# The adaLN scale and shift of the first normalisation, formed in two halves of the features

## The chip, the cores and the metric

The kernel runs on one core of one Trainium2 chip. The metric is the device time of one execution in microseconds (us). Before the change three runs gave 1685.36, 1688.07 and 1688.49 us; the median is 1688.07 us.

## The reference, cut to what matters

One layer on x of 1024 tokens by 1024 features. The change lies in what comes ahead of the first projection:

```
mod = silu(c) @ ada_w + ada_b                  # (1024) @ (1024, 6144)
sh1, sc1, gt1, sh2, sc2, gt2 = split(mod, 6)
h    = rmsnorm(x, pre_mix_g) * (1 + sc1) + sh1
proj = h @ w_in
q_r, k_r, v_r, g_r, q_s, k_s, v_s, a_r, a_s = split(proj)
```

Behind it stand retention, stick-breaking attention, the gated merge, the output projection and a squared-ReLU MLP with its own adaLN. None of these is edited, apart from a shifted count on one semaphore.

## The kernel before, in words

All matrix products are float32 split into a high and a low part (fp32r), so that each product is three passes: high by high, low by high, high by low. Weights stream from memory in pieces of 1024 columns through two slots of `raw`. ScalarE makes the high part of the first pieces (`piece_high`, L1518), GpSimd the low part (L724).

The opening (the first 54 us) does this. SyncE's queue issues, in this order: small vectors, weight piece 0, rows of x for four token tiles, then `ada`, then piece 1, then the other four token tiles of x. `ada` holds the columns of `ada_w` for scale and shift: 16 slices of 128 partitions by 1024 columns (512 KB each, 8 MB in all), slice n = 8 v + k being the k-th block of 128 rows of vector v (v = 0 scale, v = 1 shift). They go into the sixteen slots of `ada_s`, which occupies the same memory as `a_hi` and `a_lo`, the split activations that are written afterwards.

The product silu(c) @ `ada` is shared out. VectorE forms, for each vector, a running sum over seven of the eight slices (slice times a scalar per partition plus the sum so far, L2132 and L2135). TensorE then adds up the 128 partitions: `ada_columns` runs eight float32 matmuls with one moving column (a vector of ones), each with another block of 128 columns as its stationary operand; the trace records each of these eight as two, so that one slice is x16. The slices in `ADA_PE` go to TensorE directly, with silu(c) as the moving column. Its order is written out by hand: slice 2, the transposes of the first six of the eight feature chunks of tokens 0 to 511 (`x_transposed`, L1003, four per chunk), `ada_summed(0)`, slice 10, `keep_busy(36)`, `ada_summed(1)`, `keep_busy(12)`. `keep_busy` (L1033) transposes data whose result nobody reads.

When both vectors stand in PSUM, VectorE adds biases and gains (`scale1`, `shift1`, L2142 to L2144) and raises `ada_ev` by 2. From there a pipeline runs over the eight chunks of 128 features: ScalarE scales and shifts a chunk in PSUM (`scale_x`, L1538), VectorE splits it into `a_hi` and `a_lo` (`split_x`, L2151 and L2153), and TensorE multiplies it into the first two output tiles (`stick_tile(0)` and `stick_tile(1)`, six matmuls of 512 columns per chunk, L1044 to L1046). Behind the scalings of chunks 2 to 5 ScalarE squares the token tiles 4 to 7 (`square_x`, L1527), and behind chunk 7 it takes their root (`root_x(1)`, L1531, with a table load). VectorE inverts the root, scales these four token tiles (L2160), and only then TensorE can transpose chunks 8 to 10, which are the same features of tokens 512 to 1023. VectorE's `low(0)` and `low(1)` (L2167) stand behind that scaling in its queue, and the first scores of the attention wait for them.

GpSimd makes no low part of piece 1 until `ada_ev` is 2; SyncE's load of the next weight piece waits for GpSimd.

Of the kernel before, what the change touches and what calls it, by code (L numbers as in the profile page):

```python
# [8 lines left out]
P = 128  # L9
D = 1024  # L10
S = 1024
T = S // P
KC = D // P
HALF = 512
# [42 lines left out]
ADA_V = 8  # L57
# [8 lines left out]
C_C, C_PREMIX, C_PREFFN, C_ADAB, C_GN = 0, 8, 16, 24, 72  # L66
# [36 lines left out]

CHUNKS_AFTER = {1: (8, 9, 10), 2: (11, 12, 13), 3: (14, 15)}

ADA_PE = (2, 10)
ADA_RING = 3
ADA_ORDER = (1, 0, 2, 4, 3, 5)
TT = ((0, 0), (1, 0), (0, 1), (1, 1))
# [118 lines left out]
def build_block(nc, x, wstream, ada, ada_rows, smalls, pos, ident, maskd, dprime, adab, postg, out, m1_dram, mods, x2_dram, ops, aops):  # L228
    f32, f32r, bf16, i32 = mybir.dt.float32, mybir.dt.float32r, mybir.dt.bfloat16, mybir.dt.int32
    ALU, ACT = mybir.AluOpType, mybir.ActivationFunctionType  # L230
    ds = bass.ds
    ctx = ExitStack()
    with ctx:
# [3 lines left out]
        def sb(name, shape, dt, c=ctx):  # L237
            return c.enter_context(nc.sbuf_tensor(name, shape, dt))
# [23 lines left out]
            ah_f = sb("ah_f", [P, KC, S], f32, c)  # L262
            al_f = sb("al_f", [P, KC, S], f32, c)
        with ExitStack() as c:
            ada_s = sb("ada_s", [P, 2 * ADA_V, D], f32, c)
        with ExitStack() as c:
            hid = sb("hid", [P, 4, S], f32, c)
            w2 = sb("w2", [P, 4, RAW], f32, c)
# [112 lines left out]

        def chunk_bank(u):

            return ps[:, 2 + u % 6 if u < 8 else 4 + (u - 8) % 3, :]

        def x_slot(i):

            return xs[:, (i + 4) % T, :]
# [72 lines left out]
        def _(sp):  # L461
# [11 lines left out]

            def ada_load(n, lo, hi):

                sp.dma_start(ada_s[:, lo:hi, :], ada[lo:hi, :, :].rearrange("k p n -> p k n")).then_inc(ada_in[n], 16)

            sp.dma_start(sm[:, :], smalls[:, :]).then_inc(smalls_in, 16)
            sp.dma_start(pos_i[:, :], pos[:, :]).then_inc(smalls_in, 16)
# [223 lines left out]
        def _(pool):  # L703
# [14 lines left out]
            for n in range(PC_GATE + 2):  # L718
                for h in range(2):
                    part = slice(h * RAW, (h + 1) * RAW)  # L720
                    pool.wait_ge(stick_whi, 2 * n + h + 1)
                    if n == 1 and h == 0:
                        pool.wait_ge(ada_ev, 2)
                    nc.gpsimd.tensor_tensor(w_lo[:, n % 2, part], raw[:, h, :], w_hi[:, n % 2, part].bitcast(f32),  # L724
                                            ALU.subtract).then_inc(w_split, 2)
            for j, free in ((2, 4), (3, 8), (4, 16), (5, 20)):
# [224 lines left out]
        def _(pe):  # L951
# [41 lines left out]
            def x_transposed(u):  # L993

                th, c = divmod(u, KC)
                if u in (0, 8):
                    pe.wait_ge(n1_x, 4 * (th + 1))
                if u in (6, 7):
                    pe.wait_ge(n1_split, 2 * (u - 5))
                if u >= 11:  # L1000
                    pe.wait_ge(n1_split, 2 * (u - 2))
                for q in range(4):
                    last = nc.tensor.transpose(chunk_bank(u)[:, q * P:(q + 1) * P],  # L1003
                                               x_slot(4 * th + q)[:, c * P:(c + 1) * P], id_f[:, :])
                last.then_inc(n1_tr, 1)

            def ada_columns(v, rows_, vector, start, stop):

                for c in range(KC):
                    last = nc.tensor.matmul(ps[:, 0, v * KC + c:v * KC + c + 1], rows_[:, c * P:(c + 1) * P], vector,  # L1010
                                            start=(start and c == 0), stop=stop, skip_group_check=True)
                return last

            def ada_slice(n):

                v, k = divmod(n, ADA_V)
                if n == 2:
                    pe.wait_ge(c_ready, 2)
                pe.wait_ge(ada_in[n // 2 if n < 15 else 8], 16)
                return ada_columns(v, ada_s[:, n, :], silu_c[:, k:k + 1], n == 2, False)  # L1020

            def ada_summed(v):

                pe.wait_ge(ada_sum, 7 if v == 0 else 14)
                return ada_columns(v, sg[:, v, :, :].rearrange("p h n -> p (h n)"), ones[:, 0:1], False, True)

            ada_slice(2)
            for u in range(6):
                x_transposed(u)
            def keep_busy(n):  # L1030

                for q in range(n):
                    nc.tensor.transpose(ps[:, 1, q % 4 * P:(q % 4 + 1) * P], x_slot(q % 4)[:, 0:P], id_f[:, :])  # L1033

            ada_summed(0)
            ada_slice(10)
            keep_busy(36)
            ada_summed(1).then_inc(ada_mm, 1)
            keep_busy(12)


            def passes(outp, hi, lo, r_hi_, r_lo_, start, stop, skip=False):
# [89 lines left out]
                     lambda k: tuple(a[:, k, th * HALF:(th + 1) * HALF] for a in (a_hi, a_lo)), KC)  # L1132

            for k in range(KC):
                pe.wait_ge(n1_split, 2 * (k + 1))
                stick_tile(0, k, k + 1)
                stick_tile(1, k, k + 1)
                if k < 2:
                    x_transposed(6 + k)
            for u in CHUNKS_AFTER[1]:  # L1140
                x_transposed(u)
            for U in range(ALL_UNITS + 2):
# [15 lines left out]
            def ada_row(v):  # L1158

                pe.wait_ge(ada_acc, 8 * v + 8)  # L1160
                if v == 3:
                    pe.wait_ge(ada_ev, 2 + 2 * v)
                for hv in range(2):
                    last = nc.tensor.matmul(ada_bank(v, hv), ones[:, 0:1], acc[:, v, hv, :], start=True, stop=True)
                last.then_inc(ada_mm, 1)

            for g in range(GATE_G):
                ea, ev = EA_GATE + 8 * g, EV_GATE + 8 * g
                n = PC_GATE + 3 * g
# [337 lines left out]
        def _(act):  # L1507
# [7 lines left out]
            def piece_high(n, h):  # L1515

                act.wait_ge(raw_full[h], 16 * (n + 1))
                nc.scalar.activation(w_hi[:, n % 2, h * RAW:(h + 1) * RAW], raw[:, h, :], ACT.Copy).then_inc(stick_whi, 1)  # L1518
# [4 lines left out]
            def square_x(i):  # L1523

                if i in (0, 2) or i >= 4:
                    act.wait_ge(x_rows_in[i // 2 if i < 4 else i - 2], 16)
                own(nc.scalar.activation(sq[:, :], x_slot(i), ACT.Square, scale=D ** -0.5, accum_out=tiny[:, i:i + 1]))  # L1527
# [19 lines left out]
            act.wait_ge(ang_ready, 2)  # L1547
            nc.scalar.activation(sinT[:, :, :], ang[:, :, :], ACT.Sin).then_inc(trig_done, 1)
            nc.scalar.activation(cosT[:, :, :], angk[:, :, :], ACT.Sin, bias=tiny[:, 90:91], scale=-1.0).then_inc(trig_done, 1)
            piece_high(1, 0)  # L1550
            piece_high(1, 1)
            act.wait_ge(ada_ev, 2)
            for u in range(KC):
                scale_x(u)
                if 2 <= u < 6:
                    square_x(u + 2)
            root_x(1)


# [71 lines left out]

            def row_out(v):

                act.wait_ge(ada_mm, 1 + v + 1)
                for hv in range(2):
                    nc.scalar.activation(acc[0:1, v, hv, :], ada_bank(v, hv), ACT.Copy).then_inc(ada_ev, 1)
                act.wait_ge(ada_ev, 2 + 2 * v + 2)
                act.dma_start(mods[v:v + 1, :], acc[0:1, v, :, :].rearrange("p a n -> p (a n)")).then_inc(mods_out, 16)

            for g in range(GATE_G):  # L1640
# [443 lines left out]
        def _(dve):  # L2084
# [34 lines left out]
            def recip_x(th):  # L2119

                dve.wait_ge(n1_root, th + 1)
                V.reciprocal(tiny[:, 24 + 4 * th:28 + 4 * th], tiny[:, 16 + 4 * th:20 + 4 * th]).then_inc(n1_recip, 1)

            done = 0
            for n in range(2 * ADA_V):
                if n in ADA_PE:
                    continue
                v, k = divmod(n, ADA_V)
                sums = sg[:, v, :, :].rearrange("p h n -> p (h n)")
                dve.wait_ge(ada_in[n // 2 if n < 15 else 8], 16)  # L2130
                if k == 0:
                    last = V.tensor_scalar(sums, ada_s[:, n, :], silu_c[:, k:k + 1], None, ALU.mult)  # L2132
                else:
                    dve.wait_ge(ada_sum, done)
                    last = V.scalar_tensor_tensor(sums, ada_s[:, n, :], silu_c[:, k:k + 1], sums, ALU.mult, ALU.add)  # L2135
                last.then_inc(ada_sum, 1)
                done += 1
                if n == 1:
                    recip_x(0)

            dve.wait_ge(ada_mm, 1)
            own(V.tensor_tensor(scale1[:, :], ps[:, 0, 0:KC], sm[:, C_ADAB + 8:C_ADAB + 16], ALU.add))  # L2142
            V.scalar_tensor_tensor(scale1[:, :], scale1[:, :], 1.0, sm[:, C_PREMIX:C_PREMIX + KC], ALU.add, ALU.mult).then_inc(ada_ev, 1)
            V.tensor_tensor(shift1[:, :], ps[:, 0, KC:2 * KC], sm[:, C_ADAB:C_ADAB + 8], ALU.add).then_inc(ada_ev, 1)  # L2144

            def split_x(u):

                th, c = divmod(u, KC)
                cols = slice(th * HALF, (th + 1) * HALF)
                dve.wait_ge(n1_sc, u + 1)  # L2150
                V.tensor_copy(a_hi[:, c, cols], chunk_bank(u)).then_inc(n1_split, 1)  # L2151
                dve.wait_ge(n1_split, 2 * u + 1)
                V.tensor_tensor(a_lo[:, c, cols], chunk_bank(u), a_hi[:, c, cols].bitcast(f32), ALU.subtract).then_inc(n1_split, 1)  # L2153

            for u in range(KC):
                split_x(u)
            recip_x(1)
            dve.wait_ge(n1_recip, 2)
# [722 lines left out]
```

## Time and profile before

The profiled execution took 1687.58 us; the span from its first to its last instruction is 1685.7 us, at a mean granted TensorE clock of 0.996.

| engine | busy us | share of the span |
|---|---|---|
| TensorE (PE) | 1642.1 | 97% |
| TensorE weight loads (PEld, beside PE) | 1363.4 | 81% |
| VectorE (DVE) | 1089.7 | 65% |
| GpSimd (POOL) | 764.0 | 45% |
| ScalarE (ACT) | 679.2 | 40% |

Busy time is summed over instructions, registers and semaphores left out. A row of the timeline gives the start, the length from the first to the last instruction of a merged group, the engine, the source line, the operation, what it writes and reads, and its count; in square brackets stands the idle time ahead of it and what ended that. A group that is cut by the edge of a window shows only the part inside.

### The profile page before, as it was taken

The numbers are of one execution on the slowest core, as the hardware profiler recorded it, in microseconds if no ns is written. First come the engines' busy times: TensorE is split into PE (matmuls) and PEld (weight loads), VectorE is DVE, ScalarE is ACT, GpSimd is POOL, SyncE is SP. The second block draws the span as 40 slices with busy tenths as digits, with TensorE's granted clock in tenths as the row PEclk, the third lists the DMA queues.
The fourth block names the chain that finished last, engine by engine and source line by source line (L and its number), as shares of the span: only waits on it lengthen the run. The fifth ranks groups of instructions, "written<-read, shape, count | busy, mean of one in ns | idle before, by whom it ended". The sixth has DMA issues, their size and how long they took to land.

```text
span 1685.7 us, 25037 instructions
## 1 busy us (share of the span) xinstructions
PE 1642.1 (97%) x9632; PEld 1363.4 (81%) x9632; DVE 1089.7 (65%) x1374; ACT 679.2 (40%) x1152; POOL 764.0 (45%) x313
## 2 busy tenths in 40 slices
PE   5999999999999999999899999998999999999998
PEld 5887877776989898988688998787888888888876
DVE  6788788767649484855136267799574838383736
ACT  5566666301224343424201166335343443535352
POOL 2011111245535353535534832763758584858550
PEclk9999999999999999999999999999999999999999
DMA  9012121286755251435411554637675665748272
GB/s 355 25 59 93 39 79 61 87 312 214 265 225 205 100 229 39 165 116 188 183 38 51 175 176 159 228 113 283 228 301 207 254 250 198 309 151 352 89 294 100
DMA packets 65400, 294.66 MB, mean 175 GB/s; under 512 B 8084, under 2 KB 8980, under 8 KB 54680
## 3 DMA queue, kind: packets, MB, share of 16 engines
q1 hardware_dynamic: 53264, 264.86, 41.8%
q10 hardware_dynamic: 12040, 28.47, 4.6%
q8 instruction: 66, 1.08, 0.3%
q14 instruction: 30, 0.25, 0.0%
HBM read 257.64 MB, written 35.67 MB: 174 GB/s over the span
## 4 chain that ended last, share of the span: by engine, by line
PE 77%; DVE 11%; DMA 4%; issue 3%; ACT 3%; POOL 1%; SPq 0%; POOLq 0%; DVEq 0%; ACTq 0%
PE ps L1044 6%; PE ps L1046 6%; PE ps L1045 6%; PE ps L1395 6%; PE ps L1397 6%; PE ps L1396 6%; PE ps L958 5%; PE ps L959 5%; PE ps L1440 4%; PE ps L960 4%; PE ps L1439 4%; PE ps L1438 4%; DMA ada_r<-ada_rows 2%; PE ps L1248 2%; DVE acc L2264 2%
## 5 line engine op out<-in xcount | busy, mean ns | idle before, releaser
L1395 PE MATMUL ps<-w_hi,f_hi 128*128 128x512 f32 x440 | 174.8, 397 | 4.9 <-issue 3.0
L1397 PE MATMUL ps<-w_hi,f_lo 128*128 128x512 f32 x440 | 174.4, 396 | 0.0
L1396 PE MATMUL ps<-w_lo,f_hi 128*128 128x512 f32 x440 | 174.4, 396 | 0.0
L724 POOL TENSOR_TENSOR w_lo<-raw,w_hi 128x1024 fp32r<-128x1024 f32 x16 | 41.8, 2621 | 229.0 <-ACT w_hi L1518 202.5
L811 POOL TENSOR_TENSOR w_lo<-w,w_hi 128x1024 fp32r<-128x1024 f32 x34 | 85.0, 2504 | 110.2 <-ACT w_hi L1957 65.1
L1440 PE MATMUL ps<-ring,w_hi 128*128 128x512 f32 x336 | 134.0, 399 | 0.0
L1439 PE MATMUL ps<-ring,w_lo 128*128 128x512 f32 x336 | 132.4, 394 | 0.0
L1438 PE MATMUL ps<-ring,w_hi 128*128 128x512 f32 x336 | 131.7, 392 | 0.0
L711 POOL TENSOR_TENSOR w_hi<-raw,zero 128x1024 fp32r<-128x1024 f32 x26 | 54.0, 2076 | 156.9 <-DMA raw<-wstream 69.9
L2223 DVE TENSOR_TENSOR_SCAN uu<-uu 128x512 f32<-128x512 f32 (+7 forms) x96 | 100.0, 1083 | 37.5 <-ACT uu L1611 37.5
L2687 DVE TENSOR_TENSOR hid<-hid,ps 128x512 f32<-128x512 f32 x48 | 32.7, 683 | 131.3 <-PE ps L1440 131.3
L741 POOL TENSOR_TENSOR w_lo<-raw,w_hi 128x1024 fp32r<-128x1024 f32 x24 | 60.0, 2505 | 115.2 <-ACT w_hi L1665 114.6
L2717 DVE TENSOR_TENSOR m<-m,ps 128x512 f32<-128x512 f32 x160 | 100.3, 679 | 16.8 <-PE ps L1397 16.1
L958 PE MATMUL ps<-r_hi,w_hi 128*128 128x512 f32 x256 | 102.2, 399 | 6.1 <-issue 6.1
L1395 PEld LDWEIGHTS ps<-w_hi,f_hi 128*128 128x128 f32 x440 | 82.8, 188 | 26.9 <-issue 7.1
L811 POOL TENSOR_TENSOR w_lo<-w1s,w_hi 128x1024 fp32r<-128x1024 f32 x35 | 89.3, 2553 | 29.2 <-ACT w_hi L1957 29.2
L959 PE MATMUL ps<-r_lo,w_hi 128*128 128x512 f32 x256 | 102.3, 400 | 0.0
L960 PE MATMUL ps<-r_hi,w_lo 128*128 128x512 f32 x256 | 101.7, 397 | 0.0
L1044 PE MATMUL ps<-a_hi,w_hi 128*128 128x512 f32 x240 | 98.3, 410 | 1.4 <-DVE a_lo L2153 1.4
L1397 PEld LDWEIGHTS ps<-w_hi,f_lo 128*128 128x128 f32 x440 | 82.9, 188 | 20.2
L1396 PEld LDWEIGHTS ps<-w_lo,f_hi 128*128 128x128 f32 x440 | 82.9, 188 | 19.9
L1046 PE MATMUL ps<-a_hi,w_lo 128*128 128x512 f32 x240 | 94.7, 395 | 0.0
(329 smaller groups left out, 4838.0 us busy)
## 6 DMA issues: line engine op xcount, KB each, us to landing
ring<-ops SPq DMA_DIRECT2D x42, 2048.0 KB, 8.9
raw<-wstream SPq DMA_DIRECT2D x98, 512.0 KB, 3.4
ada_r<-ada_rows SPq DMA_DIRECT2D x32, 512.0 KB, 5.0
extra<-aops SPq DMA_DIRECT2D x16, 1024.0 KB, 7.6
w<-wstream SPq DMA_DIRECT2D x32, 512.0 KB, 3.4
r_lo<-aops SPq DMA_DIRECT2D x10, 1024.0 KB, 5.6
r_hi<-aops SPq DMA_DIRECT2D x10, 1024.0 KB, 8.3
aops<-as_r ACTq DMA_DIRECT2D x16, 512.0 KB, 3.4
```

The source lines that it names most:

```text
L811: return nc.gpsimd.tensor_tensor(out_, in0, in1, op)
L958: nc.tensor.matmul(outp, lh, rh, start=(k == 0), stop=False)
L959: nc.tensor.matmul(outp, lh, rl, start=False, stop=False)
L960: last = nc.tensor.matmul(outp, ll, rh, start=False, stop=(k == chunks - 1))
L1044: nc.tensor.matmul(outp, hi, r_hi_, start=start, stop=False, skip_group_check=skip)
L1046: return nc.tensor.matmul(outp, lo, r_hi_, start=False, stop=stop, skip_group_check=skip)
L1395: nc.tensor.matmul(bank, fh, wh, start=start, stop=False, skip_group_check=skip)
L1396: nc.tensor.matmul(bank, fh, wl, start=False, stop=False, skip_group_check=skip)
L1397: return nc.tensor.matmul(bank, fl, wh, start=False, stop=stop, skip_group_check=skip)
L1438: nc.tensor.matmul(banks[:, m, :], wh, xh, start=(start and k == 0), stop=False, skip_group_check=not start)
L1439: nc.tensor.matmul(banks[:, m, :], wl, xh, start=False, stop=False, skip_group_check=not start)
L1440: last = nc.tensor.matmul(banks[:, m, :], wh, xl, start=False, stop=(k == 3), skip_group_check=not start)
```

## The change: what it does

The host cuts `ada` by halves of the features: slice n = 8 h + k now holds, for half h of the features, 512 columns of scale beside 512 columns of shift. The slices still number sixteen, with the same bytes and the same order of loading. The second eight go four slots further back in `ada_s` (`ada_at`), so that the split chunks 0 to 3 can be written while they are still in use. The result columns move from PSUM bank 0 to bank 7, the first eight chunk banks become four, and `keep_busy` writes bank 6.

- TensorE takes slices 2, 10, 12 and 14 (before: 2 and 10); VectorE keeps seven slices of the first half and five of the second.
- TensorE's order is: slice 2, the transposes of chunks 0 to 3, `keep_busy(16)`, `ada_summed(0)`, `keep_busy(24)`; then in the loop over chunks: chunks 0 to 3 multiplied, each followed by the transposes of chunk k + 4; then, ahead of chunk 4, slices 10, 12 and 14, `ada_summed(1)`, `keep_busy(12)`; then chunks 4 to 7.
- VectorE's order is: slices 0 to 8 of its share, `modulation(0)` (scale and shift of the first half), slice 9, `split_x` of chunks 0 to 3, slices 11, 13 and 15, `modulation(1)`, `split_x` of chunks 4 to 7.
- ScalarE scales chunks 0 to 3 after `modulation(0)`, then makes the high parts of weight piece 1 (before: ahead of all scaling), then scales chunks 4 to 7 with one squared token tile behind each.
- GpSimd's low part of piece 1 waits for `ada_ev` 4 instead of 2; later waits on `ada_ev` and `ada_mm` count two and one more.

```
-ADA_PE = (2, 10)
+ADA_PE = (2, 10, 12, 14)
+ADA_SUMS = (7, 12)
...
                     if n == 1 and h == 0:
-                        pool.wait_ge(ada_ev, 2)
+                        pool.wait_ge(ada_ev, 4)
...
             ada_slice(2)
-            for u in range(6):
+            for u in range(4):
                 x_transposed(u)
-            ada_summed(0)
-            ada_slice(10)
-            keep_busy(36)
-            ada_summed(1).then_inc(ada_mm, 1)
-            keep_busy(12)
+            keep_busy(16)
+            ada_summed(0).then_inc(ada_mm, 1)
+            keep_busy(24)
...
             for k in range(KC):
+                if k == 4:
+                    for n in ADA_PE[1:]:
+                        ada_slice(n)
+                    ada_summed(1).then_inc(ada_mm, 1)
+                    keep_busy(12)
                 pe.wait_ge(n1_split, 2 * (k + 1))
                 stick_tile(0, k, k + 1)
                 stick_tile(1, k, k + 1)
-                if k < 2:
-                    x_transposed(6 + k)
+                if k < 4:
+                    x_transposed(4 + k)
...
+            act.wait_ge(ada_ev, 2)
+            for u in range(4):
+                scale_x(u)
             piece_high(1, 0)
             piece_high(1, 1)
-            act.wait_ge(ada_ev, 2)
-            for u in range(KC):
+            act.wait_ge(ada_ev, 4)
+            for u in range(4, KC):
                 scale_x(u)
-                if 2 <= u < 6:
-                    square_x(u + 2)
+                square_x(u)
             root_x(1)
...
+            def modulation(v):
+                cs = slice(4 * v, 4 * v + 4)
+                dve.wait_ge(ada_mm, v + 1)
+                own(V.tensor_tensor(scale1[:, cs], ps[:, 7, 4 * v:4 * v + 4], sm[:, C_ADAB + 8 + 4 * v:C_ADAB + 12 + 4 * v], ALU.add))
+                V.scalar_tensor_tensor(scale1[:, cs], scale1[:, cs], 1.0, sm[:, C_PREMIX + 4 * v:C_PREMIX + 4 * v + 4], ALU.add, ALU.mult).then_inc(ada_ev, 1)
+                V.tensor_tensor(shift1[:, cs], ps[:, 7, KC + 4 * v:KC + 4 * v + 4], sm[:, C_ADAB + 4 * v:C_ADAB + 4 * v + 4], ALU.add).then_inc(ada_ev, 1)
...
+                if n == ADA_V:
+                    modulation(0)
+                if n == ADA_V + 1:
+                    for u in range(4):
+                        split_x(u)
+
+            modulation(1)
+            for u in range(4, KC):
                 split_x(u)
```

## Rows read from the trace of the kernel before

**Rows 1.** Waits of TensorE over the span: us in total, times, longest.
```profile
PE ps L1010 <- DMA ada_s<-ada: 17.5, 1, 17.5
...
PE ps L1044 <- DVE a_lo L2153: 1.4, 1, 1.4
...
PE ps L1003 <- DVE xs L2160: 0.6, 1, 0.6
```

**Rows 2.** Chain of waits, 10 to 60 us: start, length, what held it.
```profile
26.89 3.80 PE ps L1010 x32
...
53.71 1.53 PE ps L1003 x12
```

**Rows 3.** Timeline of TensorE, 17 to 41 us.
```profile
17.49 3.54 PE L1010 MATMUL ps<-silu_c,ada_s 128*128 128x1 f32 x16 [17.49 <-DMA ada_s<-ada]
21.50 5.38 PE L1003 MATMUL ps<-id_f,xs 128*128 128x128 f32 x24 [0.47 <-ACT xs L1546]
26.68 2.22 PE L1010 MATMUL ps<-ones,sg 128*128 128x1 f32 x16
...
36.18 1.84 PE L1010 MATMUL ps<-ones,sg 128*128 128x1 f32 x16
37.89 1.51 PE L1033 MATMUL ps<-id_f,xs 128*128 128x128 f32 x12
```

**Rows 4.** Stretches: length, busy time by engine, granted clock, DMA share, GB/s.
```profile
21.50:26.70 5.20, 5.20 (x25) 5.20 (x26) 4.89 (x5) 2.07 (x3) 0.00 (x0) 1.00 1.03 410
26.70:30.90 4.20, 4.20 (x36) 4.20 (x36) 2.75 (x3) 0.00 (x0) 0.00 (x0) 1.00 1.03 410
30.90:34.30 3.40, 3.40 (x18) 3.40 (x17) 3.15 (x3) 0.28 (x1) 0.00 (x0) 0.50 1.04 411
34.30:39.40 5.10, 5.10 (x47) 4.86 (x45) 1.77 (x5) 2.70 (x4) 0.72 (x1) 1.00 1.01 399
```

**Rows 5.** Timeline of VectorE, slices 7 and 15.
```profile
24.12 1.29 DVE L2135 SCALAR_TENSOR_TENSOR sg<-ada_s,silu_c,sg 128x1024 f32<-128x1024 f32 x1
...
34.36 1.28 DVE L2135 SCALAR_TENSOR_TENSOR sg<-ada_s,silu_c,sg 128x1024 f32<-128x1024 f32 x1
```

**Rows 6.** Timeline of all engines, 38 to 44 us, modulation and first chunks.
```profile
38.06 0.17 DVE L2142 TENSOR_TENSOR scale<-ps,sm 128x8 f32<-128x8 f32 x1 [2.42 <-PE ps L1010]
...
38.54 2.09 ACT L1538 ACTIVATE ps<-ps,shift,scale 128x512 f32<-128x512 f32 x3 [0.96 <-DVE shift L2144]
...
39.33 0.69 DVE L2151 CAST a_hi<-ps 128x512 fp32r<-128x512 f32 x1 [0.82 <-ACT ps L1538]
...
40.66 0.68 DVE L2151 CAST a_hi<-ps 128x512 fp32r<-128x512 f32 x1
...
40.80 0.50 PE L1044 MATMUL ps<-a_hi,w_hi 128*128 128x512 f32 x1 [1.40 <-DVE a_lo L2153]
...
41.73 0.75 ACT L1538 ACTIVATE ps<-ps,shift,scale 128x512 f32<-128x512 f32 x1
...
42.65 0.48 PE L1044 MATMUL ps<-a_hi,w_hi 128*128 128x512 f32 x1
...
43.58 0.75 ACT L1538 ACTIVATE ps<-ps,shift,scale 128x512 f32<-128x512 f32 x1
```

**Rows 7.** Timeline of ScalarE and VectorE, 47 to 60 us, the second token half.
```profile
48.71 1.28 ACT L1531 ACT_TABLE_LOAD   x1
...
50.92 2.74 DVE L2160 TENSOR_SCALAR xs<-xs,tiny 128x1024 f32<-128x1024 f32 x4
...
53.58 1.28 DVE L2167 SCALAR_TENSOR_TENSOR qk_lo<-ps,qk_hi 128x512 fp32r<-128x512 f32 x2
```

**Rows 8.** Timeline of GpSimd, 30 to 120 us.
```profile
38.68 4.71 POOL L724 TENSOR_TENSOR w_lo<-raw,w_hi 128x1024 fp32r<-128x1024 f32 x2 [26.53 <-DVE shift L2144]
86.25 5.28 POOL L724 TENSOR_TENSOR w_lo<-raw,w_hi 128x1024 fp32r<-128x1024 f32 x2 [42.86 <-ACT w_hi L1518]
```

**Rows 9.** The page: chain that ended last, share of the span by line.
```profile
PE ps L1044 6%; PE ps L1046 6%; PE ps L1045 6%; PE ps L1395 6%; PE ps L1397 6%; PE ps L1396 6%; PE ps L958 5%; PE ps L959 5%; PE ps L1440 4%; PE ps L960 4%; PE ps L1439 4%; PE ps L1438 4%; DMA ada_r<-ada_rows 2%; PE ps L1248 2%; DVE acc L2264 2%
```

More of the change, by code:

```diff
@@ L264, in build_block @@
         with ExitStack() as c:
-            ada_s = sb("ada_s", [P, 2 * ADA_V, D], f32, c)
+            ada_s = sb("ada_s", [P, 2 * ADA_V + 4, D], f32, c)
         with ExitStack() as c:
@@ L382, in chunk_bank, with ada_at @@
         def chunk_bank(u):
-            return ps[:, 2 + u % 6 if u < 8 else 4 + (u - 8) % 3, :]
+            return ps[:, 2 + u % 4 if u < 8 else 4 + (u - 8) % 3, :]
+        def ada_at(n):
+            return n if n < ADA_V else n + 4
         def x_slot(i):
@@ L474, in ada_load @@
             def ada_load(n, lo, hi):
-                sp.dma_start(ada_s[:, lo:hi, :], ada[lo:hi, :, :].rearrange("k p n -> p k n")).then_inc(ada_in[n], 16)
+                sp.dma_start(ada_s[:, ada_at(lo):ada_at(lo) + hi - lo, :], ada[lo:hi, :, :].rearrange("k p n -> p k n")).then_inc(ada_in[n], 16)
             sp.dma_start(sm[:, :], smalls[:, :]).then_inc(smalls_in, 16)
@@ L997, in x_transposed @@
                     pe.wait_ge(n1_x, 4 * (th + 1))
-                if u in (6, 7):
-                    pe.wait_ge(n1_split, 2 * (u - 5))
+                if 4 <= u < KC:
+                    pe.wait_ge(n1_split, 2 * (u - 3))
                 if u >= 11:
@@ L1009, in ada_columns @@
                 for c in range(KC):
-                    last = nc.tensor.matmul(ps[:, 0, v * KC + c:v * KC + c + 1], rows_[:, c * P:(c + 1) * P], vector,
+                    at = KC * (c // 4) + 4 * v + c % 4
+                    last = nc.tensor.matmul(ps[:, 7, at:at + 1], rows_[:, c * P:(c + 1) * P], vector,
                                             start=(start and c == 0), stop=stop, skip_group_check=True)
@@ L1019, in ada_slice @@
                 pe.wait_ge(ada_in[n // 2 if n < 15 else 8], 16)
-                return ada_columns(v, ada_s[:, n, :], silu_c[:, k:k + 1], n == 2, False)
+                return ada_columns(v, ada_s[:, ada_at(n), :], silu_c[:, k:k + 1], n == 2, False)
             def ada_summed(v):
-                pe.wait_ge(ada_sum, 7 if v == 0 else 14)
+                pe.wait_ge(ada_sum, ADA_SUMS[v])
                 return ada_columns(v, sg[:, v, :, :].rearrange("p h n -> p (h n)"), ones[:, 0:1], False, True)
-            ada_slice(2)
-            for u in range(6):
-                x_transposed(u)
             def keep_busy(n):
                 for q in range(n):
-                    nc.tensor.transpose(ps[:, 1, q % 4 * P:(q % 4 + 1) * P], x_slot(q % 4)[:, 0:P], id_f[:, :])
-            ada_summed(0)
-            ada_slice(10)
-            keep_busy(36)
-            ada_summed(1).then_inc(ada_mm, 1)
-            keep_busy(12)
+                    nc.tensor.transpose(ps[:, 6, q % 4 * P:(q % 4 + 1) * P], x_slot(q % 4)[:, 0:P], id_f[:, :])
+            ada_slice(2)
+            for u in range(4):
+                x_transposed(u)
+            keep_busy(16)
+            ada_summed(0).then_inc(ada_mm, 1)
+            keep_busy(24)
             def passes(outp, hi, lo, r_hi_, r_lo_, start, stop, skip=False):
@@ L1161, in ada_row @@
                 if v == 3:
-                    pe.wait_ge(ada_ev, 2 + 2 * v)
+                    pe.wait_ge(ada_ev, 4 + 2 * v)
                 for hv in range(2):
@@ L1632, in row_out @@
             def row_out(v):
-                act.wait_ge(ada_mm, 1 + v + 1)
+                act.wait_ge(ada_mm, 2 + v + 1)
                 for hv in range(2):
                     nc.scalar.activation(acc[0:1, v, hv, :], ada_bank(v, hv), ACT.Copy).then_inc(ada_ev, 1)
-                act.wait_ge(ada_ev, 2 + 2 * v + 2)
+                act.wait_ge(ada_ev, 4 + 2 * v + 2)
                 act.dma_start(mods[v:v + 1, :], acc[0:1, v, :, :].rearrange("p a n -> p (a n)")).then_inc(mods_out, 16)
@@ L2122, in recip_x, with split_x @@
                 V.reciprocal(tiny[:, 24 + 4 * th:28 + 4 * th], tiny[:, 16 + 4 * th:20 + 4 * th]).then_inc(n1_recip, 1)
+            def split_x(u):
+                th, c = divmod(u, KC)
+                cols = slice(th * HALF, (th + 1) * HALF)
+                dve.wait_ge(n1_sc, u + 1)
+                V.tensor_copy(a_hi[:, c, cols], chunk_bank(u)).then_inc(n1_split, 1)
+                dve.wait_ge(n1_split, 2 * u + 1)
+                V.tensor_tensor(a_lo[:, c, cols], chunk_bank(u), a_hi[:, c, cols].bitcast(f32), ALU.subtract).then_inc(n1_split, 1)
+            def modulation(v):
[4 more added lines that the diff above has]
+                V.tensor_tensor(shift1[:, cs], ps[:, 7, KC + 4 * v:KC + 4 * v + 4], sm[:, C_ADAB + 4 * v:C_ADAB + 4 * v + 4], ALU.add).then_inc(ada_ev, 1)
             done = 0
@@ L2131, in _ @@
                 if k == 0:
-                    last = V.tensor_scalar(sums, ada_s[:, n, :], silu_c[:, k:k + 1], None, ALU.mult)
+                    last = V.tensor_scalar(sums, ada_s[:, ada_at(n), :], silu_c[:, k:k + 1], None, ALU.mult)
                 else:
                     dve.wait_ge(ada_sum, done)
-                    last = V.scalar_tensor_tensor(sums, ada_s[:, n, :], silu_c[:, k:k + 1], sums, ALU.mult, ALU.add)
+                    last = V.scalar_tensor_tensor(sums, ada_s[:, ada_at(n), :], silu_c[:, k:k + 1], sums, ALU.mult, ALU.add)
                 last.then_inc(ada_sum, 1)
@@ L2139, in _ @@
                     recip_x(0)
[L2141 to L2155, printed above, removed]
+                if n == ADA_V:
[5 more added lines that the diff above has]
+            for u in range(4, KC):
                 split_x(u)
@@ L2858 @@
         "wstream": weight_pieces(*(A(w)[0] for w in (w_in, w_ret_branch, w_sb_branch, w_out, w_ff1, w_ff2))),
-        "ada": np.concatenate([aw[v] for v in ADA_ORDER[:2]]),
+        "ada": np.concatenate([np.concatenate([aw[v][:, :, h * HALF:(h + 1) * HALF] for v in ADA_ORDER[:2]], axis=2) for h in range(2)]),
         "ada_rows": np.concatenate([aw[v][:, :, h * HALF:(h + 1) * HALF].reshape(4, 2, P, HALF).transpose(0, 2, 1, 3).reshape(4, P, RAW)
```

## The prediction

> **What bounds the kernel now.** I read the waits of TensorE first, then the chain of waits through the opening, then the timelines of that stretch, then the clock by stretches. TensorE is busy for 97% of the span, and its list of waits holds only three that belong to the opening [rows 1]: 17.5 us until the first slice of `ada`, 1.4 us at the first product, and 0.6 us at chunk 8, where it waits for the second token half. From chunk 8 on it hardly waits for anybody, so what the change does to the start of that transpose, 53.71 us [rows 2], is what it does to the end of the kernel. The question is when that transpose starts.
>
> In the kernel before, the path to it is this. VectorE ends the last slice at 34.36 + 1.28 = 35.64 us [rows 5]. TensorE is still in its filler transposes and adds up the partitions from 36.18 to 38.02 us [rows 3]. VectorE starts the modulation at 38.06 us, ScalarE scales chunk 0 at 38.54 us, the first product follows at 40.80 us [rows 6]. The eight scalings with four squares run to 48.71 us, when the table for the root is loaded; the scaled tokens and chunk 8 follow 5.00 us after that [rows 2, 7]. So I call E the moment when the last partition sum ends: 38.02 us before. Chunk 8 starts 15.69 us after E.
>
> **The change part by part.**
>
> *First half, up to its modulation.* The loads keep bytes and order, so slice 7 is summed at 24.12 + 1.29 = 25.41 us as before [rows 5]. TensorE gets there later. From 21.50 us it transposes 16 blocks of four chunks and 16 fillers, 32 in all, where 24 took 5.38 us, 0.224 each [rows 3]. The 12 fillers at 37.89 us took 1.51 us, 0.126 each, so the earlier ones ran at the lower of the two rates (1.2 instead of 2.4 GHz), although the column of the granted clock shows 1.00 there [rows 4]. The 16 column matmuls behind them took 2.22 us against 1.84 us at 36.18 us [rows 3], so the rate rose inside them, some 0.7 us in (three records at 0.22, thirteen at 0.12), at about 27.4 us. The 32 transposes then end at about 28.1 us (at the low rate throughout 28.7 us), `ada_summed(0)` takes 1.84 us to 29.95 us, and the modulation runs from 30.0 to 30.5 us as at 38.06 to 38.54 us [rows 6].
>
> *First product.* ScalarE scales chunk 0 by 31.2 us. VectorE has slice 9 first, 1.28 us, to 31.8 us; then high and low part of chunk 0, as from 39.33 us to the product at 40.80 us [rows 6], 1.47 us: TensorE starts at 33.3 us, 7.5 us sooner than before. The 24 fillers (3.0 us at 0.126, up to 5.4 us at 0.224) end at 33.0 to 35.3 us; I take nothing for them, since the stretch ahead holds 1.8 us of column matmuls among transposes and not 4 us of them, and keep up to 2 us for the range.
>
> *Chunks 0 to 3.* Chunk plus transposes took 40.80 to 42.65 us, 1.85 us [rows 6]. VectorE delivers a chunk each 1.33 us (39.33 to 40.66), so TensorE sets the pace: 4 x 1.85 = 7.4 us, to 40.7 us. Beside it VectorE ends its splits at 31.8 + 4 x 1.33 = 37.1 us and slices 11, 13 and 15 at about 41.3 us.
>
> *Ahead of chunk 4.* Here stands work that the kernel before had in TensorE's idle time or not at all on it: slices 10, 12 and 14 are 48 records, and 32 such records took 3.80 us in the chain [rows 2], 0.119 each: 5.7 us. `ada_summed(1)` adds 1.84 us. All its slices had landed and its sums were ready (41.3 us), so nothing is waited for, but the instructions stand in TensorE's order between chunk 3 and chunk 4 and nothing covers them. At the full rate E = 40.7 + 5.7 + 1.84 = 48.25 us, 10.2 us later than before.
>
> *The clock.* The stretches show a fall to 0.50 from 30.9 to 34.3 us, with TensorE busy all the time; what it had done ahead, for 4.2 us from 26.7 us, was 32 records of one-column matmuls, and what it did until the rate returned was transposes [rows 4]. The change puts 64 such records in a row. If the clock falls again 4.2 us into them, at 44.9 us, 35 are done; the other 29 take 0.22 us each as at 17.49 us (3.54 us for 16 [rows 3]), 6.4 instead of 3.4 us. I take these 3.0 us: E = 51.25 us, 13.2 us late. The bounds: nothing, and up to 5.2 us with a fall already 1.5 us into them.
>
> *Behind E.* Modulation and first scaling cost the same 0.5 us. Then four scalings with four squares, not eight with four: ScalarE's round of one of each is 1.85 us (41.73 to 43.58 [rows 6]), so 4 x 1.85 = 7.4 us against 48.71 - 38.54 = 10.17 us: 2.8 us gained. From the table load to chunk 8 the same 5.0 us. The products of chunks 4 to 7 end some 3.2 us ahead of chunk 8, so twelve fillers at the half rate (2.7 us) and one or two chunks at it hide there.
>
> *What else moves.* GpSimd's low part of piece 1 starts about 13 us later, at 52 us, and takes 4.71 us; the third output tile, behind the transposes of chunks 8 to 10, is the first to need it, and GpSimd's next work was at 86.25 us, awaited from ScalarE [rows 8]. SyncE's load of piece 2 behind it moves as much and has the same slack. ScalarE's high parts of piece 1 come behind chunk 3 in a gap. Slots, banks and the host's layout cost nothing: no load, copy or wait is added by them. VectorE's two slices fewer buy nothing, since TensorE is later than VectorE.
>
> *Sum.* E + 13.2 us, less 2.8 us: chunk 8 starts 10.4 us later, near 64.1 us. Against the profiled execution of 1687.58 us that is 1698.0 us. The median of the runs shown is 1688.07 us, 0.5 us above the profiled one, which I leave in the range.
>
> The Trainium skill ("TensorE: Matmul & The Clock Gate", section "Back-to-back issue gap") lists about 60 cycles for a moving operand of up to 64 columns, with an issue floor near 25 ns. By that the 64 records would take an estimated 1.6 us instead of 7.5 us and E would come at 42.3 us, a loss of only some 1.5 us in all. The rows of this trace, 0.115 to 0.119 us per record with a fresh weight load each, decide against it.
>
> **The rivals.**
>
> *The clock stays up.* TensorE is never idle from 33.3 us to E, and in 34.3 to 39.4 us, with 16 column records and transposes around them, the clock stayed at 1.00 [rows 4]. Then the 3.0 us are not paid: +7.4 us, 1695.0 us. Against it stands the stretch from 30.9 us, which was half rate without any idle time ahead of it. The Trainium skill (the same page, section "What's actually happening") has the half rate as the state after an idle window; read so, a busy TensorE would keep its clock.
>
> *The clock falls twice.* The 24 fillers run at the half rate too, the first product starts at 34.4 to 35.3 us, and everything behind it moves with it: 1.1 to 2 us on top, about 1700 us. For it: the fall at 30.9 us came just where the new fillers stand. Against it: they follow fewer column records.
>
> *The delay is swallowed.* Place: the later stretch in which the loads of `ada_rows` stand on the chain (2% of the span [rows 9], some 34 us). If these loads were timed from the opening and not from the attention, a later attention would find them already there, and as far as 10 us of that wait went away the kernel would be no slower: 1687 to 1690 us, and below 1687.6 us from the point where the wait that goes exceeds the delay. Against it: SyncE waits for ScalarE's last store in the attention before it issues them, and TensorE's own list shows no wait there.
>
> *The head start survives.* If chunk 8 were not decided by the second half, the 7.5 us gained at the first product would stand, 1680 us. That needs E below 40.8 us, the point from which it decides; TensorE only reaches the column matmuls at 40.7 us, so they would have to cost nothing.
>
> **How the numbers follow.** The forecast (+10.4 us) 0.5, clock stays 0.22, clock falls twice 0.2, swallowed or cheap columns 0.06, head start 0.02. The predicted time is that of the forecast, 1698.0 us. The range goes from 1692.5 us (columns or squares cheaper than the rows by a third of the loss) to 1702 us (both falls, and 0.5 to 2 us for the offset of the runs and a half-rate start of the attention). A difference within 0.2%, 3.4 us, can't be told from none. Slower by more than that 0.93, within it 0.04, faster 0.03.
>
> **What would show it.** First product at 33 to 35 us. Then, between the fourth and the fifth chunk's products, 64 records of L1010 in a row, 7.5 us at 1.00 or 10.5 us with a stretch at 0.50. The table load for the root near 59 us instead of 48.71 us, chunk 8 near 64 us instead of 53.71 us, a wait of about 3 us of TensorE for the scaled tokens ahead of it, and from there the timeline of before, moved by one and the same amount. The prediction is wrong if chunk 8 starts before 57 us, if the columns between chunks 3 and 4 overlap other work, or if the offset at chunk 8 isn't found again at the end.

## The result and the profile after

The changed kernel took 1697.52 us (median of four runs, 1696.7 to 1698.78) against 1687.59 us for the kernel before in the same comparison: a ratio of 1.0061, 95% interval 1.0044 to 1.0079, so it is slower by 7.4 to 13.3 us. The profiled execution took 1697.01 us, its span is 1695.2 us (before 1685.7 us).

The timeline of TensorE in the changed kernel, 17 to 70 us, answers to [rows 3] and to the first product in [rows 6]. L1016 are the one-column matmuls, L1036 the fillers, L1048 the products:

```profile
28.50 1.84 PE L1016 MATMUL ps<-ones,sg 128*128 128x1 f32 x16
30.20 2.82 PE L1036 MATMUL ps<-id_f,xs 128*128 128x128 f32 x24
33.38 0.50 PE L1048 MATMUL ps<-a_hi,w_hi 128*128 128x512 f32 x1 [0.36 <-DVE a_lo L2142]
...
40.85 6.30 PE L1016 MATMUL ps<-silu_c,ada_s 128*128 128x1 f32 x48
47.01 3.55 PE L1016 MATMUL ps<-ones,sg 128*128 128x1 f32 x16
50.42 2.80 PE L1036 MATMUL ps<-id_f,xs 128*128 128x128 f32 x12
53.32 0.80 PE L1048 MATMUL ps<-a_hi,w_hi 128*128 128x512 f32 x1
```

The first product is there at 33.38 us, 7.4 us sooner than before. Then the four chunks run until 40.85 us, and from there 64 records of one-column matmuls stand in a row until 50.56 us: this is E, 12.5 us later than the 38.02 us of before. The last sum's 16 records took 3.55 us, not 1.84 us.

The stretches of the changed kernel (length, busy time of PE, PEld, DVE, ACT and POOL, granted clock, DMA share, GB/s), as [rows 4]:

```profile
40.80:45.40 4.60, 4.60 (x43) 4.60 (x41) 0.91 (x1) 0.00 (x0) 0.00 (x0) 0.97 0.01 4
45.40:50.60 5.20, 5.20 (x26) 5.20 (x26) 0.00 (x1) 0.00 (x0) 0.00 (x0) 0.50 0.00 0
50.60:55.40 4.80, 4.70 (x17) 3.91 (x17) 3.16 (x7) 4.27 (x7) 4.20 (x2) 0.50 0.16 44
55.40:60.50 5.10, 4.97 (x20) 3.35 (x19) 3.16 (x6) 5.04 (x9) 0.51 (x1) 1.00 0.51 169
60.50:63.00 2.50, 0.03 (x1) 0.00 (x0) 2.50 (x5) 0.62 (x2) 0.00 (x0) 1.00 0.00 0
63.09:66.50 3.41, 3.41 (x31) 3.17 (x32) 3.04 (x5) 2.70 (x4) 0.00 (x0) 1.00 0.00 0
```

Between 40.8 and 50.6 us nobody else works: VectorE has 0.91 us left and ScalarE and GpSimd have none. TensorE is busy all the time, and the clock falls to half about 4.5 us into the columns. It stays there through the fillers and the first products of chunk 4, and is back at 1.00 ahead of chunk 8 and behind it.

The end of the opening, from the timeline of all engines, 58 to 66 us, answers to [rows 7] and to chunk 8 in [rows 2]:

```profile
58.45 1.28 ACT L1540 ACT_TABLE_LOAD   x1
...
60.29 2.74 DVE L2180 TENSOR_SCALAR xs<-xs,tiny 128x1024 f32<-128x1024 f32 x4
...
63.09 1.53 PE L1008 MATMUL ps<-id_f,xs 128*128 128x128 f32 x12 [2.56 <-DVE xs L2180]
```

Chunk 8 starts at 63.09 instead of 53.71 us, 9.4 us late, and TensorE has waited 2.56 us for the scaled tokens. To see whether this lateness reaches the end, a marker far behind the opening is of use: the loads of `ada_rows`, which SyncE issues behind the attention. Of the kernel before and of the changed one, the line that issues them (shortest, median and longest issue in ns, first and last start in us):

```profile
L498 SPq DMA_DIRECT2D ada_r<-ada_rows x32: 327/328/538, 299.4 to 421.5; - x32
```

```profile
L503 SPq DMA_DIRECT2D ada_r<-ada_rows x32: 327/328/1202, 308.7 to 430.5; - x32
```

From chunk 8 to the first of these loads it is 299.4 - 53.71 = 245.7 us before and 308.7 - 63.09 = 245.6 us after; from there to the end of the span 1386.3 and 1386.5 us. The whole difference is made in the first 63 us and is handed on. Behind the marker the offset drifts by about 1 us and comes back: the 32 transposes of `fs_f` (L1348 before, L1357 after) start at 1040.2 us before and at 1050.6 us after, 10.4 us later, while the spans differ by 9.5 us. So the end agrees with chunk 8 to about 1 us, and not to a tenth.

### The profile page after: what moved, and what is told of

It is laid out like the page before. It is cut to its first block, busy times and chain, and to the rows that moved or that the text cites. A ratio compares the mean times of both kernels' runs of the same rounds, so it can differ in the third digit from the quotient of the medians.

```text
span 1695.2 us, 25108 instructions
## 1 busy us (share of the span) xinstructions
PE 1650.4 (97%) x9668; PEld 1370.8 (81%) x9668; DVE 1077.4 (64%) x1375; ACT 678.0 (40%) x1152; POOL 763.0 (45%) x313
## 4 chain that ended last, share of the span: by engine, by line
PE 77%; DVE 10%; DMA 5%; ACT 3%; issue 2%; POOL 2%; SPq 0%; POOLq 0%; DVEq 0%; ACTq 0%
PE ps L1048 6%; PE ps L1404 6%; PE ps L1406 6%; PE ps L1405 6%; PE ps L1050 6%; PE ps L1049 6%; PE ps L963 5%; PE ps L964 5%; PE ps L1449 4%; PE ps L965 4%; PE ps L1448 4%; PE ps L1447 4%; DMA ada_r<-ada_rows 2%; PE ps L1257 2%; PE ps L1101 2%
## 5 line engine op out<-in xcount | busy, mean ns | idle before, releaser
L1048 PE MATMUL ps<-a_hi,w_hi 128*128 128x512 f32 x240 | 99.1, 413 | 0.6 <-DVE a_lo L2142 0.4
L1049 PE MATMUL ps<-a_lo,w_hi 128*128 128x512 f32 x240 | 95.1, 396 | 0.0
```

The source lines that it names most:

```text
L1048: nc.tensor.matmul(outp, hi, r_hi_, start=start, stop=False, skip_group_check=skip)
L1049: nc.tensor.matmul(outp, hi, r_lo_, start=False, stop=False, skip_group_check=skip)
```

## The experiments

The table gathers the readings of the traces, in us: first product, E (end of the second half's partition sum), chunk 8, first load of `ada_rows`. The ratios are to the kernel before, in the same comparison. Its median there was 1687.59 us beside the changed kernel, 1688.25 us beside the next four rows and 1686.93 us beside the last three, so times of different groups are compared by their ratios. The intervals of four variants (transposes instead, slices between chunks, root early, wait filled) overlap that of the changed kernel; what one edit is worth is therefore read from the traces, one execution of each kernel.

| kernel | first product | E | chunk 8 | marker | marker less chunk 8 | median | ratio (95%) |
|---|---|---|---|---|---|---|---|
| before | 40.80 | 38.02 | 53.71 | 299.4 | 245.7 | 1687.59 | 1 |
| changed | 33.38 | 50.56 | 63.09 | 308.7 | 245.6 | 1697.52 | 1.0061 (1.0044 to 1.0079) |
| slices left out | 31.94 | 42.28 | 54.81 | 301.8 | 247.0 | 1692.02 | 1.0020 (1.0010 to 1.0029) |
| transposes instead | 31.39 | 45.93 | 58.44 | 305.6 | 247.2 | 1694.93 | 1.0041 (1.0027 to 1.0055) |
| slices between chunks | 32.48 | 47.11 | 59.65 | 306.8 | 247.2 | 1695.85 | 1.0042 (1.0025 to 1.0059) |
| root early | 33.02 | 50.63 | 59.62 | 305.2 | 245.6 | 1693.81 | 1.0035 (1.0023 to 1.0046) |
| between and early | 33.66 | 48.33 | 56.80 | 302.5 | 245.7 | 1690.20 | 1.0015 (1.0006 to 1.0024) |
| wait filled | 31.70 | 46.35 | 58.87 | 304.5 | 245.6 | 1693.99 | 1.0035 (1.0021 to 1.0048) |
| rebalanced | 31.79 | 43.62 | 52.09 | 297.9 | 245.8 | 1687.26 | 1.0002 (0.9993 to 1.0012) |

The first product wanders between 31.4 and 33.7 us, for two reasons that the traces show: the first slice of `ada` is there at 17.4 to 18.4 us, and the clock first rises at another moment in each run, so that the 16 fillers ahead of the first sum take 1.91 to 3.21 us in the kernels that share this first part. So E is best read as a distance from the first product: 17.2 us in the changed kernel.

**The slices left out.**

```
                 if k == 4:
-                    for n in ADA_PE[1:]:
-                        ada_slice(n)
                     ada_summed(1).then_inc(ada_mm, 1)
```

> Slices 10, 12 and 14 of ada are left out altogether (their part of the second half's scale and shift is missing); all else as changed. Theory (the loss is what stands in TensorE's order between chunks 3 and 4): the partition sum then waits for VectorE's last slice, 41.7 us, and ends at 43.6 instead of 50.6 us; the clock stays at 1.00; chunk 8 starts 7 us sooner, near 56.1 instead of 63.1 us, about 1690.5 us against 1697.5 us. Rival A (the loss is the squares and the root, which the change puts behind the last scalings): chunk 8 moves by less than 2 us. Rival B (the loss was the clock alone): chunk 8 moves by 2 to 3 us.

The timeline of TensorE in this kernel, 22 to 66 us:

```profile
40.33 1.95 PE L1016 MATMUL ps<-ones,sg 128*128 128x1 f32 x16 [0.77 <-DVE sg L2161]
...
54.81 1.54 PE L1008 MATMUL ps<-id_f,xs 128*128 128x128 f32 x12 [2.54 <-DVE xs L2178]
```

The sum now waits 0.77 us for VectorE and ends 10.3 us after the first product, 6.8 us sooner than in the changed kernel. Chunk 8 comes 8.3 us sooner: those 6.8 us, and 1.4 us from an earlier first product. Rivals A and B allowed 2 and 3 us and fall. The columns in TensorE's order are the largest part of the loss, 6.8 of 9.4 us at chunk 8. The time is 1.5 us above what was expected, though, and chunk 8 was even 1.3 us sooner than expected. From chunk 8 to the end of the span this kernel takes 1635.9 us against 1632.1 us in the changed one. Of these 3.8 us, 1.4 us lie ahead of the marker. The other 2.4 us lie behind it, 2.0 us of them between the first and the last load of `ada_rows` (301.8 to 425.6 us against 308.7 to 430.5 us); what causes these no run shows. The stretches of this kernel:

```profile
42.00:45.00 3.00, 2.58 (x15) 2.17 (x14) 1.78 (x5) 2.19 (x4) 2.08 (x1) 0.59 0.00 0
52.20:54.80 2.60, 0.06 (x1) 0.00 (x0) 2.60 (x5) 0.65 (x2) 0.00 (x0) 1.00 0.00 0
54.80:57.00 2.20, 2.19 (x18) 2.01 (x18) 1.84 (x3) 1.50 (x3) 0.00 (x0) 0.82 0.00 0
57.00:60.00 3.00, 3.00 (x18) 2.89 (x17) 2.92 (x5) 2.66 (x6) 0.00 (x0) 0.56 0.02 5
```

The clock fell twice. The fall behind the sum, in the first row, contradicts the expected 1.00, but is hidden: TensorE waits for the scaled tokens in the second row anyway. The fall behind chunk 8, in the last two rows, is not hidden. None of the theories had it; it is taken up below.

**Transposes in the place of the columns.**

```
-                    for n in ADA_PE[1:]:
-                        ada_slice(n)
+                    keep_busy(48)
```

> The 48 column records of slices 10, 12 and 14 are replaced by 48 filler transposes, which take as long at the full rate (0.117 us each); the slices' part is missing from the second half's scale and shift. Theory: the clock stays at 1.00, the partition sum ends near 48.4 instead of 50.6 us, chunk 8 starts near 60.9 us, about 1695.3 us: the fall of the clock cost 2.2 us and no more. Rival A (any such length of TensorE work drops the clock): 63 us again, 1697.5 us. Rival B (the clock was most of the loss): chunk 8 below 57 us.

```profile
38.84 5.40 PE L1036 MATMUL ps<-id_f,xs 128*128 128x128 f32 x48
44.09 1.84 PE L1016 MATMUL ps<-ones,sg 128*128 128x1 f32 x16
...
58.44 2.56 PE L1008 MATMUL ps<-id_f,xs 128*128 128x128 f32 x12 [2.53 <-DVE xs L2179]
```

These rows are from its timeline of TensorE. With transposes the clock stays up (first stretch below), and E comes 14.5 us after the first product instead of 17.2 us. So the half rate is worth 2.6 us in the changed kernel (2.2 us were expected), and the other 4 us of the columns' price is plain order. Rival A, a fall for any TensorE work of that length, falls, and so does rival B.

The last row holds the second surprise at its clearest: the 12 transposes of chunk 8 took 2.56 us, where the changed kernel has 1.53 us. Its stretches:

```profile
38.84:44.10 5.26, 5.26 (x51) 5.26 (x50) 0.88 (x1) 0.00 (x0) 0.00 (x0) 1.00 0.10 40
55.90:58.40 2.50, 0.01 (x1) 0.00 (x0) 2.50 (x5) 0.60 (x1) 0.00 (x0) 1.00 0.00 0
58.40:61.80 3.40, 3.36 (x19) 2.91 (x20) 2.83 (x5) 2.25 (x3) 0.00 (x0) 0.55 0.00 0
```

TensorE is idle for 2.5 us ahead of chunk 8, and the attention starts at the half rate.

**The slices between the chunks.**

```
-                    for n in ADA_PE[1:]:
-                        ada_slice(n)
...
                     x_transposed(4 + k)
+                if k < 3:
+                    ada_slice(ADA_PE[1 + k])
```

> Slices 10, 12 and 14 are taken one each behind chunks 0, 1 and 2 instead of in a row behind chunk 3; nothing is left out. Theory: the same work of TensorE, so the sum ends near 48.4 us, if products of 512 columns between the slices keep the clock at 1.00; chunk 8 near 60.9 us, about 1695.3 us. Rival (the clock falls for single-column records wherever they stand): the products of chunks 1 to 3 run at half rate too and chunk 8 starts at 64 to 67 us, 1698 to 1701 us.

Its timeline of TensorE:

```profile
34.41 1.84 PE L1016 MATMUL ps<-silu_c,ada_s 128*128 128x1 f32 x16
38.03 1.84 PE L1016 MATMUL ps<-silu_c,ada_s 128*128 128x1 f32 x16
41.65 1.84 PE L1016 MATMUL ps<-silu_c,ada_s 128*128 128x1 f32 x16
45.27 1.84 PE L1016 MATMUL ps<-ones,sg 128*128 128x1 f32 x16
...
59.65 2.33 PE L1008 MATMUL ps<-id_f,xs 128*128 128x128 f32 x12 [2.54 <-DVE xs L2180]
```

Two stretches of it, around the slices and from chunk 8 on:

```profile
32.50:47.10 14.60, 14.60 (x105) 13.34 (x106) 7.55 (x9) 2.33 (x3) 0.00 (x0) 1.00 0.49 194
59.60:63.00 3.40, 3.35 (x21) 2.91 (x21) 3.03 (x5) 2.47 (x4) 0.00 (x0) 0.59 0.00 0
```

Each slice runs at the full rate, and E is 14.6 us behind the first product: the same 64 records cost 2.6 us less when products stand between them. The rival falls. The time fell by less than chunk 8 moved, for the same reason as above: 247.2 us from chunk 8 to the marker instead of 245.6 us.

**Squares, root and scaling of the second token half ahead of the second modulation.**

```
-            act.wait_ge(ada_ev, 4)
-            for u in range(4, KC):
-                scale_x(u)
-                square_x(u)
+            for i in range(4, T):
+                square_x(i)
             root_x(1)
+            act.wait_ge(ada_ev, 4)
+            for u in range(4, KC):
+                scale_x(u)
...
+            recip_x(1)
+            ...
             modulation(1)
             for u in range(4, KC):
                 split_x(u)
-            recip_x(1)
-            ...
```

> ScalarE squares token tiles 4 to 7 and takes their root ahead of its wait for the second modulation, and VectorE scales these tiles ahead of the second modulation; nothing else is changed. Theory: the partition sum still ends near 50.6 us; behind it only TensorE's four chunks remain, so that chunk 8 starts right behind chunk 7, near 60.0 instead of 63.1 us, about 1694.5 us. Rival (the tail of squares and root is the main loss): 1688 to 1690 us. Rival (the squares in the gap hold VectorE or ScalarE up): no gain, 1697 us or more.

```profile
40.48 6.74 PE L1016 MATMUL ps<-silu_c,ada_s 128*128 128x1 f32 x48
47.08 3.55 PE L1016 MATMUL ps<-ones,sg 128*128 128x1 f32 x16
...
59.62 1.47 PE L1008 MATMUL ps<-id_f,xs 128*128 128x128 f32 x12
```

E stays where it was, although the first product came 0.4 us sooner: the row of 64 records took 10.2 us here and 9.7 us in the changed kernel, so the size of the half rate's price varies from run to run. Chunk 8 follows E by 9.0 us instead of 12.5 us: its row of the timeline has no wait in brackets any more. So the tail of squares, root and scaling cost 3.5 us beyond what TensorE needs, and it is a second, separate price, not the main one. The distance to the marker is 245.6 us.

**Both edits in one.**

The two diffs above, applied together.

> Both earlier edits in one: slices 10, 12 and 14 behind chunks 0, 1 and 2, and squares, root and scaling of the second token half ahead of the second modulation. Theory (two separate prices, the columns' half rate with what follows it, and the tail behind E): first product at 32.5 to 33.4 us, partition sum done 14.6 us later, chunk 4's product 2.75 us after that, four chunks of 1.40 us, so chunk 8 starts at 55.5 to 56.5 us, 2 to 3 us later than the kernel before (53.71 us), and the time is 1689.5 to 1690.5 us. Rival (the two edits remove the same stall, so the gains don't add): 1693 us or more.

Its timeline of TensorE:

```profile
33.66 0.50 PE L1048 MATMUL ps<-a_hi,w_hi 128*128 128x512 f32 x1 [0.37 <-DVE a_lo L2143]
...
46.49 1.84 PE L1016 MATMUL ps<-ones,sg 128*128 128x1 f32 x16
...
56.80 1.47 PE L1008 MATMUL ps<-id_f,xs 128*128 128x128 f32 x12
```

The gains add: E 14.7 us behind the first product, chunk 8 at 8.5 us behind E, 1690.2 us. Chunk 8 came 0.3 us behind the expected range, as the first product did. The kernel is still slower than before (1.0006 to 1.0024): chunk 8 is 3.1 us later than in it. From the first product to chunk 8 it takes 23.1 us, where the kernel before took 12.9 us; the head start of 7.1 us covers only a part of these 10.2 us. Between the two points TensorE now has the three slices (1.84 us each), the second sum (1.84 us) and the 2.8 us from there to chunk 4's first product (48.33 to 51.09 us). This split is worked out from the trace and was not tried by itself.

**The wait ahead of chunk 8 filled**, on top of the kernel with the slices between the chunks:

```
+            for q in range(20):
+                nc.tensor.transpose(ps[:, 6, q % 4 * P:(q % 4 + 1) * P], id_f[:, :], id_f[:, :])
             for u in CHUNKS_AFTER[1]:
                 x_transposed(u)
```

> The kernel with the slices between the chunks (1695.9 us), with 20 filler transposes put into TensorE's wait of 2.5 us ahead of chunk 8; nothing else is changed. There the granted clock fell to 0.50 right when chunk 8 started, and from chunk 8 to the end of the span it took 1634.75 us where the changed kernel takes 1632.1 us. Theory (that idle wait lets the clock fall, and the attention's start pays for it): chunk 8 still at about 59.7 us, clock 1.00 behind it, 1632.1 us to the end, so about 1693.3 us. Rival (the 2.6 us come from something else in the attention's start): the clock stays up, and yet 1695.9 us.

Timeline and then stretches of this kernel:

```profile
56.16 2.34 PE L1150 MATMUL ps<-id_f 128*128 128x128 f32 x20
58.87 1.53 PE L1008 MATMUL ps<-id_f,xs 128*128 128x128 f32 x12 [0.36 <-DVE xs L2182]
```

```profile
56.16:58.50 2.34, 2.34 (x21) 2.10 (x19) 2.34 (x4) 0.75 (x2) 0.00 (x0) 1.00 0.00 0
58.87:62.30 3.43, 3.43 (x31) 3.19 (x32) 3.06 (x5) 2.72 (x4) 0.00 (x0) 1.00 0.00 0
```

The clock stays at 1.00, and from chunk 8 to the marker it takes 245.6 us again, 1.6 us less than without the fillers. The theory holds as far as the marker. To the end of the span it expected 1632.1 us and 1633.3 us came; behind the marker the traces differ among themselves by up to 2.6 us (1386.3 us before, 1388.9 us with the slices left out), also where nothing near them was edited, so the other 1.2 us can't be put down to the opening. The times can't decide between theory and rival: the ratios of the two kernels, 1.0042 and 1.0035, have intervals that overlap. What the theory rests on is the traces: three of the four kernels with the empty wait of 2.5 us take 247.0 to 247.2 us from chunk 8 to the marker, and all kernels in which this wait is absent, short or filled take 245.6 to 245.8 us. As the fourth, the changed kernel, has the empty wait and 245.6 us, one trace with the wait filled doesn't exclude chance by itself.

**A rebalanced version, meant to beat both.** The core of its edits:

```
-            keep_busy(16)
+            keep_busy(8)
             ada_summed(0).then_inc(ada_mm, 1)
-            keep_busy(24)
+            ada_slice(10)
+            keep_busy(8)
...
+                if k == 1:
+                    ada_slice(12)
...
-                if n == ADA_V:
+                if n == ADA_V + 3:
                     modulation(0)
```

> A version meant to beat both: slice 10 in the place of the fillers behind the first partition sum, slice 12 behind chunk 1, slice 14 on VectorE; slices 9 and 11 on VectorE ahead of the first modulation, where it waited; token tiles 4 to 7 loaded ahead of weight piece 1, squared and rooted while ScalarE is free, and scaled on ScalarE behind the last chunk; the second half's sums in a bank of their own; 8 fillers for 16. Theory: first product at 32.3 us, TensorE reaches the second sum at 41.5 us and ends it at 43.3 us, chunk 4 at 46.0 us, chunk 8 at 51.6 us, 2 us sooner than the kernel before: 1685.5 to 1686.5 us. Rival (a short idle wait ahead of chunk 4 or chunk 8 lets the clock fall and eats that): 1687.5 to 1690 us.

Its timeline of TensorE and, behind it, a stretch:

```profile
31.79 0.78 PE L1049 MATMUL ps<-a_hi,w_hi 128*128 128x512 f32 x1
...
46.38 0.50 PE L1049 MATMUL ps<-a_hi,w_hi 128*128 128x512 f32 x1 [1.39 <-DVE a_lo L2147]
...
52.09 1.47 PE L1008 MATMUL ps<-id_f,xs 128*128 128x128 f32 x12
```

```profile
30.00:33.00 3.00, 3.00 (x14) 2.81 (x14) 2.92 (x5) 1.99 (x3) 0.00 (x0) 0.51 1.02 407
```

Chunk 8 starts 1.6 us sooner than before, close to the 2 us expected, and the marker is 1.5 us sooner. Two groups of column matmuls stood in a row ahead of the first product here, and the first chunks partly ran at the half rate behind them. The fall that the rival expected behind a short wait did not come: the clock stood at 1.00 from 36 to 59 us, past the wait of 1.39 us ahead of chunk 4. The measured ratio, 0.9993 to 1.0012, can't be told from 1, so no version here beats the kernel before by a measurable amount. The interval reaches from 1.2 us faster to 2.0 us slower, so the 1.5 us that this trace has gained at the marker isn't found in the times; where it goes no run shows.

## Why the prediction was right, and which sizes were off

The forecast was 1698.0 us, slower; measured were 1697.52 us. By its steps:

- *First product.* 33.3 us forecast, 33.38 us measured. That the fillers behind the first sum cost nothing held too: they ended at 33.0 us and the product waited for VectorE. That it came within 0.1 us is luck, though: the first slice was there 0.5 us later than before (17.98 against 17.49 us), the first sum ended at 30.34 instead of 29.95 us, and the way from there to the product took 3.0 us instead of 3.3 us; in the experiments with the same first part the product came between 31.39 and 33.66 us.
- *Four chunks, then the columns.* Forecast to begin at 40.7 us, begun at 40.85 us. Leaving the three slices out took 6.8 us off the way from the first product to E, so the uncovered work in TensorE's order is the main term, as forecast. VectorE's sums for the second half were put at about 41.3 us, where the prediction's own terms add up to 41.0 us; they ended at 41.70 us, ahead of TensorE's use of them at 47.01 us, so nothing hung on it.
- *The clock.* It fell as forecast, 4.5 us into the columns where 4.2 us were taken over from the kernel before. The term was sized somewhat too large for this trace: 64 records took 9.7 us where 10.5 us were summed (10.2 us in the root-early kernel). Against the runs in which the clock stayed up the half rate is worth 2.6 us, not 3.0 us. The rival in which the clock stays up is refuted; so is the one with two falls, as the 24 fillers took 2.82 us, the full rate.
- *Behind E.* Forecast 12.9 us from E to chunk 8, measured 12.5 us; the 0.4 us lie between the table load and chunk 8, 4.64 us instead of 5.0 us. The half-rate products of chunk 4 were hidden under the wait for the scaled tokens, as costed.
- *Sum.* Chunk 8 at 64.1 us forecast, 63.09 us measured: 10.4 us late against 9.4 us. Of this 1.0 us, 0.7 us is E and the rest lies behind it. The traced execution, 1697.01 us, is 1.0 us below the forecast as well; that the median of the four lies only 0.5 us below it is luck.
- *Handed on.* The offset at chunk 8 was found again at the marker and at the end of the span (9.4, 9.3 and 9.5 us), with the drift to 10.4 us in between that the result section shows. The rival in which a later stretch swallows it is refuted, and the one in which the head start survives as well.
- *The figure of about 60 cycles for a short moving operand* (the Trainium skill, "TensorE: Matmul & The Clock Gate", "Back-to-back issue gap"), listed there for the isolated gap of a single matmul, would by the prediction's estimate have made the loss 1.5 us. With a fresh weight load ahead of each, 16 records took 1.84 us at the full rate, 0.115 us each, before (36.18 us) and in the changed kernel's first sum (28.50 us): here the measurement decides.

The prediction named the wait ahead of chunk 8 and gave it no price in the sum; only the upper end of its range allowed for a half-rate start of the attention. That was right for this trace, where the clock stood at 1.00 behind the wait, but in three of the experiments a half-rate start did follow such a wait and cost 1.4 to 1.6 us.

## What to carry to other kernels

Work that is moved to an engine with a written-out order is free only in that engine's idle time. Here the early start of four chunks filled the idle stretch with 7.4 us of products, and column matmuls that had stood in that stretch, or on VectorE, came to stand uncovered behind them. Before a load is overlapped by halves, add up what stands on the busiest engine between the two halves, and what the second half's own chain (here modulation, scaling, root) costs once more. A distance between two markers, taken in each trace, separates a loss that is handed on from what varies elsewhere.

## What the runs showed of the hardware

- The clock fell to half while TensorE was busy without a gap, in a row of one-column matmuls (0.97, then 0.50, with 4.60 of 4.60 and 5.20 of 5.20 us busy). The same records with products of 512 columns between them, or transposes in the place of 48 of the 64, kept it at 1.00. The price of the fall was 2.6 us in a row of 9.7 us.
- An idle wait of 2.5 us of TensorE ahead of chunk 8 was followed by a half-rate stretch in three kernels, and the attention's first part took 1.3 to 1.6 us longer; in the one kernel with 20 filler transposes in the wait it did not. In the changed kernel a wait of the same length was followed by 1.00, so such a wait may or may not be followed by a fall; what decides it was not tried.
- The first rise of the clock came at another moment in each run. In kernels whose first part is the same, the 16 fillers around it took 1.91 to 3.21 us; with the first slice arriving at 17.39 to 18.37 us, this moved the first product by up to 2.3 us (31.39 to 33.66 us).
